# Packed constants, row-wise compression matmuls and an eighth weight slot in a fused transformer layer

## The chip, the cores and the metric

The kernel runs on the eight cores of one Trainium2 chip. Every core has its own TensorE (PE), VectorE (DVE), ScalarE (ACT), GpSimd (POOL) and SyncE (SP), and 16 DMA engines that serve all of its queues. Each core computes 32 of the 256 tokens and shares nothing with the others while it runs, so every core reads all the weights that it needs by itself. The metric is the device time of the slowest core: before the change the median of 3 runs is 793.68 us (792.96 to 795.58).

## The reference

One layer of a hybrid transformer, width 2048, 256 tokens, everything float32. Cut to its outline:

```python
h = x @ w_in
a_q, a_k, a_v, b_q, b_kv, b_g, m_q, merge = split(h)
o_a = diff_attention(a_q, a_k, a_v, lambda, subln, rel_bias)       # 8 heads, two softmaxes each
o_b = nsa_attention(b_q, b_kv, b_g, cmp_pe, cmp_w1, cmp_w2, rel_bias)
o_m = memory_attention(m_q, mem, w_mem_kv)                         # 4 heads over 256 memory rows
up = einsum('btnc,ncd->btnd', stack([o_a, o_b, o_m]), w_branch)
y = sum(sigmoid(merge) * up) @ w_out
x = layer_norm(ALPHA * x + y)
x = layer_norm(ALPHA * x + peer_ffn(x, w_q, sub_keys, u_tab, v_tab))
```

Two parts matter here. The compression inside `nsa_attention` takes windows of 32 tokens (a window every 16 tokens, 15 windows, 4 groups, keys and values):

```python
blk = raw[:, :, cidx] + pe                       # 15 windows x (32 tokens x 64 wide)
k_cmp or v_cmp = gelu(blk.reshape(..., 2048) @ w1) @ w2     # hidden width 256
```

`peer_ffn` picks 16 experts for each of 8 heads and each token out of 16384, and reads for each pick one row of 2048 floats from `u_tab` (dot product with the token) and one from `v_tab` (weighted sum).

## The kernel before

**The stream.** All the dense weights of a core are one stream of 176 blocks of 128 x 2048 floats (1 MiB). SP fetches them in the order of `STREAM` into a ring of `RING = 7` slots, `ring[n % RING]` (L343). From the eighth block on SP waits until the block that has the slot has been multiplied: `s_used` counts the multiplied blocks. PE multiplies them in the same order. "Light" blocks (helper `bands`, L610, and its like at L667 and L811) are multiplied with the core's own 32 tokens as the stationary operand, four matmuls side by side on four quarters of PE's columns. "Heavy" blocks (keys and values of all 256 tokens) are split by ACT (L388, `high`) and POOL (L360) in a high and a low part and multiplied three times (L648, L651). Nothing but the order of the program's lines sets the order of the work; every engine has a hand-written program with semaphores.

**The head.** SP issues four pieces of `x_t` (512 KB each, rows of 4 KB), then the core's own tokens `xq_t`, then the stream. ACT's queue issues thirteen transfers before ACT does any arithmetic: bias table, one-hot matrix, gate weights, identity, the memory (2 MB), and then eight constants, the last `in_iota`. PE's first wait is for `xq_t`, DVE's first product after the split of x waits for all eight constants.

**The compression.** Four blocks "cmp" hold `w1` of the keys (blocks 0 and 1) and of the values (2 and 3). At L801 each block is multiplied with 16 matmuls whose stationary operand is a 128 x 128 piece of the weights and whose moving operand is 60 window columns. The hidden values come out with the hidden index on the partitions, ACT applies gelu (L513 and after), and PE multiplies with `w2` (L825, L828).

**The experts.** POOL issues 64 gathers (L374), 32 from `u_tab` and 32 from `v_tab`, each of 128 rows of 8 KB (1 MB). Their places are `nest`: five spare pieces of memory and the ring's seven slots, so a gather waits for the one twelve before it, either for DVE's dot product (`s_dot`, L1228) or for PE's mix (`s_mixed`, L969). The descriptors of these gathers are written to an area in on-chip memory that the program reserves, 16384 bytes of each partition when nothing is said.

**The end.** After the last gather PE multiplies it, and the layer norm (L916 to L1162) and the store of 256 KB follow.

Of the kernel before, what the change touches and what calls it, by code (L numbers as in the profile page):

```python
# [28 lines left out]
ACT = mybir.ActivationFunctionType  # L29
AX = mybir.AxisListType  # L30

CORES = 8
# [27 lines left out]
RING = 7  # L60
# [32 lines left out]
SB = 53184  # L93
# [15 lines left out]

def rel_buckets():  # L110
# [8 lines left out]
def build(nc, x_t, xq_t, x_own, mem_t, stream, w_gate, tab, onehot, lam, subln, pe_cols, w2, keys_t,  # L119
          ln_params, identity, same_row, row_id, band_id, cmp_mask, iota16, u_tab, v_tab, out):  # L120
    ctx = ExitStack()
    with ctx:
# [55 lines left out]
        tab_sb = at(O_RAW + 1440, HEADS, BUCKETS + 1)  # L178
# [4 lines left out]
        hid_cmp = at(O_RAW, 2 * 2 * 64).rearrange("p (h k n) -> p h k n", h=2, k=2)  # L183

# [14 lines left out]
        xq = small(DC * ROWS).rearrange("p (c r) -> p c r", c=DC)  # L199
# [7 lines left out]
        ident, same = small(P), small(P)  # L207
        delta = small(ROWS)
        iota = small(TOPK)
        subln_sb = small(A_DV)  # L210
        pe_sb = small(32).rearrange("p (k l) -> p k l", k=2)
        cmask = small(2 * N_CMP).rearrange("p (k n) -> p k n", k=2)
        w2_sb = small(256).rearrange("p (k h n) -> p k h n", k=2, h=2)
# [19 lines left out]
        def scratch(n):  # L233
# [40 lines left out]
        s_xt = [sem(f"x_t_landed_{q}") for q in range(4)]  # L274
        s_xhi, s_xlo = sem("x_high_ready"), sem("x_low_ready")
        s_xq, s_first, s_const, s_mem, s_late = (sem(n) for n in (
            "own_x_t_landed", "first_constants_landed", "constants_landed", "memory_landed",
            "late_constants_landed"))
        s_fill, s_mask = sem("constants_filled"), sem("mask_bias_filled")
# [22 lines left out]
        s_pair, s_win, s_hid, s_w2, s_bd = (sem(n) for n in (  # L302
            "raw_paired", "windows_ready", "cmp_hidden_ready", "cmp_kv_ready", "cmp_kv_copied"))
# [74 lines left out]
        def _(act):  # L378
# [220 lines left out]
        def _(pe):  # L599
# [735 lines left out]
```

## Time and profile before

| | value |
|---|---|
| median of 3 runs | 793.68 us |
| the profiled execution | 791.09 us |
| its span, slowest core (core 2) | 789.3 us |
| spans of the eight cores | 782.9 to 789.3 us |
| PE, DVE, ACT, POOL busy | 62%, 20%, 14%, 28% |
| moved by DMA | 259.99 MB in 38305 packets, mean 329 GB/s |
| packets under 512 B | 4799 |

The span runs from the first to the last instruction of a core; the execution's own time is 1.8 us longer. A share of busy time is an average over the span. The DMA share of a stretch is the mean over the 16 DMA engines; it can come out a little above 1 in a short stretch, since a packet is booked where it starts. GB/s tells how much was moved meanwhile, so a stretch with a share near 1 and a low rate has slow packets, and one with a low share has engines without work.

### The profile page before, as it was taken

The numbers are of one execution on the slowest core, as the hardware profiler recorded it, in microseconds if no ns is written. First come the engines' busy times: TensorE is split into PE (matmuls) and PEld (weight loads), VectorE is DVE, ScalarE is ACT, GpSimd is POOL, SyncE is SP. The second block draws the span as 40 slices with busy tenths as digits, with TensorE's granted clock in tenths as the row PEclk, the third lists the DMA queues.
The fourth block names the chain that finished last, engine by engine and source line by source line (L and its number), as shares of the span: only waits on it lengthen the run. The fifth ranks groups of instructions, "written<-read, shape, count | busy, mean of one in ns | idle before, by whom it ended". The sixth has DMA issues, their size and how long they took to land.

```text
span 789.3 us, 7613 instructions; the slowest of 8 cores (782.9 to 789.3 us)
## 1 busy us (share of the span) xinstructions
PE 490.2 (62%) x3339; PEld 265.8 (34%) x3339; DVE 160.5 (20%) x274; ACT 112.7 (14%) x185; POOL 223.3 (28%) x127
## 2 busy tenths in 40 slices
PE   0268787987977987977969577566550000165664
PEld 0057565766754744545845211002210000000000
DVE  0210100010001061200322000001219997600001
ACT  0121312122212123111413101001001000000000
POOL 0042424244524222422222000000053887332300
PEclk9998889999999998988989756555755555555555
DMA  8999999999999999999999999999999999999995
GB/s 250 271 331 335 338 320 335 325 348 333 296 341 344 346 342 318 350 344 344 333 331 344 345 339 324 336 353 340 337 333 334 343 341 335 331 343 341 339 335 207
DMA packets 38305, 259.99 MB, mean 329 GB/s; under 512 B 4799, under 2 KB 6268, under 8 KB 7292
## 3 DMA queue, kind: packets, MB, share of 16 engines
q1 hardware_dynamic: 26208, 187.18, 70.7%
q0 software_dynamic: 9216, 67.11, 24.8%
q10 hardware_dynamic: 2848, 5.21, 2.2%
q8 instruction: 26, 0.43, 0.2%
q14 instruction: 7, 0.06, 0.0%
HBM read 259.20 MB, written 0.29 MB: 329 GB/s over the span
## 4 chain that ended last, share of the span: by engine, by line
DMA 59%; PE 26%; POOL 8%; ACT 2%; DVE 2%; issue 2%; SPq 0%; POOLq 0%; DVEq 0%; ACTq 0%
DMA raw_ring<-in_stream 42%; DMA main<-in_v_tab,work 9%; PE ps L651 7%; PE ps L648 6%; PE ps L610 5%; DMA work<-in_v_tab,work 4%; POOL low_ring L360 4%; DMA main<-in_u_tab,work 4%; POOL raw_ring L374 2%; PE ps L801 2%; ACT high_weights L388 2%; POOL main L374 2%; PE ps L953 1%; PE ps L730 1%; PE ps L625 1%
## 5 line engine op out<-in xcount | busy, mean ns | idle before, releaser
L360 POOL TENSOR_TENSOR low_ring<-raw_ring,high_weights 128x1024 fp32r<-128x1024 f32 x56 | 131.5, 2368 | 286.5 <-ACT high_weights L388 286.5
L610 PE MATMUL ps<-raw_ring,main 128*32 128x512 f32 x832 | 127.9, 721 | 39.2 <-DMA raw_ring<-in_stream 38.0
L651 PE MATMUL ps<-split_x,high_weights 128*128 128x256 f32 x512 | 107.9, 312 | 40.0 <-POOL low_ring L360 40.0
L651 PEld LDWEIGHTS ps<-split_x,high_weights 128*128 128x128 f32 x512 | 91.6, 219 | 53.5 <-issue 49.6
L969 PE MATMUL ps<-raw_ring,main 128*32 128x512 f32 x144 | 33.0, 1007 | 117.0 <-DVE main L1232 96.3
L388 ACT ACTIVATE high_weights<-raw_ring 128x1024 fp32r<-128x1024 f32 x56 | 56.5, 1050 | 278.4 <-DMA raw_ring<-in_stream 260.1
L651 PE MATMUL ps<-split_x,low_ring 128*128 128x256 f32 x256 | 79.0, 309 | 0.0
L648 PE MATMUL ps<-high_weights,split_x 128*128 128x512 f32 x192 | 61.7, 449 | 23.2 <-POOL low_ring L360 23.2
L374 POOL DMA_INDIRECT main<-in_u_tab,work x9 | 16.6, 1848 | 172.5 <-DVE work L1212 157.0
L610 PEld LDWEIGHTS ps<-raw_ring,main 128*32 128x32 f32 x832 | 21.8, 118 | 114.2 <-DMA raw_ring<-in_stream 80.1
L651 PEld LDWEIGHTS ps<-split_x,low_ring 128*128 128x128 f32 x256 | 56.0, 219 | 0.0
L648 PEld LDWEIGHTS ps<-high_weights,split_x 128*128 128x128 f32 x192 | 41.1, 219 | 38.7 <-POOL low_ring L360 14.9
L969 PEld LDWEIGHTS ps<-raw_ring,main 128*32 128x32 f32 x144 | 3.5, 136 | 145.2 <-DVE main L1232 96.8
L388 ACT ACTIVATE main<-ps 128x256 f32<-128x256 f32 (+5 forms) x63 | 24.6, 419 | 122.2 <-PE ps L625 38.2
L1228 DVE CUSTOM_DVE_ANT_0 main<-raw_ring,main 128x2048 f32<-128x2048 f32 x17 | 39.0, 2292 | 4.9 <-DMA raw_ring<-in_u_tab,work 3.0
L953 PE MATMUL ps<-raw_ring,main 128*32 128x256 f32 x256 | 24.6, 534 | 18.1 <-DMA raw_ring<-in_stream 18.1
L648 PE MATMUL ps<-low_ring,split_x 128*128 128x512 f32 x96 | 33.2, 431 | 0.0
L374 POOL DMA_INDIRECT raw_ring<-in_v_tab,work x18 | 22.9, 1273 | 30.8 <-PE ps L969 23.2
L1154 DVE SCALAR_TENSOR_TENSOR main<-main,ps 128x512 f32<-128x512 f32 x2 | 1.4, 686 | 143.3 <-PE ps L969 95.0
L374 POOL DMA_INDIRECT raw_ring<-in_u_tab,work x17 | 28.0, 1645 | 5.2 <-issue 4.9
L667 PE MATMUL ps<-raw_ring,main 128*32 128x256 f32 x128 | 9.7, 445 | 28.1 <-DMA raw_ring<-in_stream 28.1
L969 PE MATMUL ps<-main 128*32 128x512 f32 x72 | 17.3, 1053 | 8.5 <-DMA main<-in_v_tab,work 8.5
(175 smaller groups left out, 374.9 us busy)
## 6 DMA issues: line engine op xcount, KB each, us to landing
raw_ring<-in_stream SPq DMA_DIRECT2D x176, 1024.0 KB, 16.3
work<-in_x_t SPq DMA_DIRECT2D x4, 512.0 KB, 8.7
main<-in_mem_t ACTq DMA_DIRECT2D x1, 2048.0 KB, 21.0
main<-in_keys_t ACTq DMA_DIRECT2D x1, 1024.0 KB
main<-bias_rows ACTq DMA_DIRECT2D x4, 192.0 KB, 17.9
main<-in_w_gate ACTq DMA_DIRECT2D x1, 384.0 KB
raw_ring<-in_v_tab,work POOLq DMA_INDIRECT x18, 35.1
raw_ring<-in_u_tab,work POOLq DMA_INDIRECT x17, 25.7
```

The source lines that it names most:

```text
L360: pool.tensor_tensor(ring_lo[slot][:, part], ring[slot][:, part], w_hi[:, part].bitcast(F32), ALU.subtract).then_inc(s_split, 1)
L374: pool.indirect_dma_start(nest[m % NEST], None, table, bass.IndirectOffsetOnAxis(ap=pick_u[:, m % PICKS:m % PICKS + 1], axis=0)).then_inc( ...
L388: return act.activation(dst, src, ACT.Copy, **kw)
L610: last = pe.matmul(ps[ROWS * j:ROWS * (j + 1), bank, :], rows_t, w[:, BAND * j:BAND * (j + 1)], start=first, stop=final)
L625: last = pe.transpose(ps[:, bank, s * P:(s + 1) * P], src[:, s * P:(s + 1) * P], ident)
L648: last = pe.matmul(ps[:, 2 + t, :], x[:, 4 * (i % 4) + c, t * P:(t + 1) * P], w[:, c, :], start=first and i % 4 + c == 0, stop=final and i ...
L651: last = pe.matmul(ps[:, 2 + at_n % 2, 0:T], w[:, c, :], x[:, c, :], start=first and c == 0, stop=final and c == DC - 1)
L667: last = pe.matmul(ps[ROWS * j:ROWS * (j + 1), 4, 0:M_DH], xq[:, 2 * i + c, :], w[:, c, M_DH * j:M_DH * (j + 1)], start=i + c == 0, stop=i ...
L801: last = pe.matmul(ps[:, 6 + h, 64 * kv:64 * kv + 60], w[:, l, h * P:(h + 1) * P], windows[:, kv, 8 * (k % 2) + l, :], start=k % 2 + l == ...
L953: last = pe.matmul(ps[ROWS * j:ROWS * (j + 1), 1 + h, 0:T], rows_of[:, c % 4, c // 4, :], w[:, k, T * j:T * (j + 1)], start=c == 0, stop=c ...
L969: last = pe.matmul(ps[ROWS * j:ROWS * (j + 1), 0, :], spread[:, m, :], nest[g % NEST][:, BAND * j:BAND * (j + 1)], start=m == 0, stop=m == ...
L1228: dve.tensor_tensor_reduce(dot_out, nest[m % NEST], x_rep, 1.0, 0.0, ALU.mult, ALU.add, hidden[:, m:m + 1]).then_inc(s_dot, 1)
```

## The change

1. **Packed constants.** The core's own tokens and eight constants become one tensor `packed`, 1262 floats on each partition (631 KB), fetched by one transfer on SP's queue between x and the stream. Gate weights and lambda become one tensor (512 KB), one-hot matrix and bias table another. The two small tensors that were broadcast by the transfer itself are now stored repeated. ACT's queue issues 3 transfers at the start instead of 13, SP's 3 instead of 5: x comes in 2 pieces of 1 MB with rows of 8 KB. In all the bytes stay the same to within 5 KB.
2. **Token blocks as the stationary operand.** The four cmp blocks are cut differently: each holds a quarter of the rows for keys and values both. The stationary operand is now the 60 window columns, the moving one 256 hidden columns; the keys go to one half of PE's columns, the values to the other, 8 matmuls per block instead of 16. The hidden values come out with the windows on the partitions, so ACT applies gelu row-wise and PE transposes the result (4 transposes) and ACT copies it.
3. **Eighth slot.** `RING = 8`, 8192 bytes more of each partition. The room comes from the descriptor area of the gathers, which is set to `SCRATCH = 4096` bytes. `nest` grows to 13 places.

The core of the diff:

```diff
-RING = 7
+RING = 8
+SCRATCH = 4096
-SB = 53184
+SB = 53184 + HW
+PACKED_WIDTHS = {"xq": DC * ROWS, "identity": P, "same": P, "delta": ROWS, "iota": TOPK, "subln": A_DV, "pe": 32,
+                 "w2": 256, "cmask": 2 * N_CMP}
...
-            for q in range(4):
-                part = slice(q * 1024, (q + 1) * 1024)
+            for q in range(2):
+                part = slice(q * 2048, (q + 1) * 2048)
                 sp.dma_start(xt[:, part], x_t[:, part]).then_inc(s_xt[q], 16)
-            sp.dma_start(xq, xq_t).then_inc(s_xq, 16)
+            sp.dma_start(packed_sb, packed).then_inc(s_pack, 16)
...
-            act.dma_start(tab_sb[0:BUCKETS, :], tab).then_inc(s_first, 16)
-            for dst, src in ((onehot_sb, onehot), (wgate_sb, w_gate), (ident, identity)):
-                act.dma_start(dst, src).then_inc(s_first, 16)
+            act.dma_start(at(O_RAW, 1024), gate_lam).then_inc(s_gatelam, 16)
+            act.dma_start(at(O_RAW + 1152, BIAS_W + HEADS, BUCKETS + 1), onehot_tab).then_inc(s_table, 16)
             act.dma_start(memt, mem_t).then_inc(s_mem, 16)
-            for dst, src in ((lam_in, lam.to_broadcast([P, 256])), (subln_sb, subln.to_broadcast([P, A_DV])),
-                             (pe_sb, pe_cols), (cmask, cmp_mask), (w2_sb, w2), (same, same_row), (delta, row_id),
-                             (iota, iota16)):
-                act.dma_start(dst, src).then_inc(s_const, 16)
...
-            for h in range(2):
-                last = act.activation(hid_cmp[:, h, :, 0:60],
-                                      ps[:, 6 + h, 0:P].rearrange("p (k n) -> p k n", k=2)[:, :, 0:60],
-                                      ACT.Gelu_apprx_tanh)
-            last.then_inc(s_hid, 1)
+            for kv in range(2):
+                of = slice(64 * kv, 64 * kv + 60)
+                last = act.activation(hid_rows[of], ps[of, 6, 0:CMP_HIDDEN], ACT.Gelu_apprx_tanh)
+            last.then_inc(s_hrow, 1)
             nsa_exp(0)
+            act.wait_ge(s_hidt, 1)
+            copy(hid_cmp.rearrange("p h k n -> p k h n")[:, :, :, 0:60],
+                 ps[:, 6:8, 0:256].rearrange("p k (h n) -> p k h n", h=2)[:, :, :, 0:60]).then_inc(s_hid, 1)
             nsa_exp(1)
...
-                        w = landed(name, k).rearrange("p (l n) -> p l n", l=8)
-                        for l in range(8):
-                            for h in range(2):
-                                last = pe.matmul(ps[:, 6 + h, 64 * kv:64 * kv + 60], w[:, l, h * P:(h + 1) * P],
-                                                 windows[:, kv, 8 * (k % 2) + l, :], start=k % 2 + l == 0,
-                                                 stop=k % 2 == 1 and l == 7)
+                        w = landed(name, k).rearrange("p (v l n) -> p v l n", v=2, l=4)
+                        for l in range(4):
+                            for kv in range(2):
+                                last = pe.matmul(ps[64 * kv:64 * kv + 60, 6, 0:CMP_HIDDEN],
+                                                 windows[:, kv, 4 * k + l, :], w[:, kv, l, :], start=k + l == 0,
+                                                 stop=k == 3 and l == 3)
...
+                        if k == 2:
+                            pe.wait_ge(s_hrow, 1)
+                            for h in range(2):
+                                for kv in range(2):
+                                    of = slice(64 * kv, 64 * kv + 60)
+                                    last = pe.transpose(ps[:, 6 + kv, P * h:P * h + 60],
+                                                        hid_rows[of, h * P:(h + 1) * P], ident[of, of])
+                            last.then_inc(s_hidt, 1)
...
-    nc = bacc.Bacc("TRN2", target_bir_lowering=False, num_devices=CORES)
+    nc = bacc.Bacc("TRN2", target_bir_lowering=False, num_devices=CORES, dynamic_dma_scratch_size=SCRATCH)
```

On ACT's queue the start of the program reads so before (the names are the input tensors; `in_w` is `w2`):

```order
L390 DMA main<-in_tab 32x24
L392 DMA main<-in_onehot 33x288
L392 DMA main<-in_w_gate 128x768
L392 DMA main<-in_identity 128x128
L393 DMA main<-in_mem_t 128x4096
L397 DMA main<-in_lam 128x256
L397 DMA main<-in_subln 128x128
L397 DMA main<-in_pe_cols 128x32
L397 DMA main<-in_cmp_mask 128x30
L397 DMA main<-in_w 128x256
L397 DMA main<-in_same_row 128x128
L397 DMA main<-in_row_id 128x32
```

and so in the changed kernel:

```order
L402 DMA main<-in_gate_lam 128x1024
L403 DMA main<-in_onehot_tab 33x312
L404 DMA main<-in_mem_t 128x4096
L400 ACT_TABLE_LOAD
L400 ACTIVATE split_x<-work 128x1024 x4
```

Ten issues are gone from ACT's queue, and the memory's transfer moves from the fifth place to the third; ACT's first arithmetic stands right behind it.

On PE the stretch of the compression, between the value blocks 8 and 9 (L648, in the changed kernel L657), reads so before:

```order
L801 MATMUL ps<-main,raw_ring 128x60 x64
L779 MATMUL ps<-main 128x256 x4
L811 MATMUL ps<-raw_ring,main 32x256 x32
L825 MATMUL ps<-main 64x60 x2
L828 MATMUL ps<-main 15x64 x8
```

and so in the changed kernel:

```order
L809 MATMUL ps<-raw_ring,main 60x256 x32
L788 MATMUL ps<-main 128x256 x4
L827 MATMUL ps<-raw_ring,main 32x256 x16
L821 MATMUL ps<-main 128x60 x4
L827 MATMUL ps<-raw_ring,main 32x256 x16
L841 MATMUL ps<-main 64x60 x2
L844 MATMUL ps<-main 15x64 x8
```

64 matmuls on 60 columns become 32 on 256, and four transposes (L821) stand in the middle of the four wv_mem blocks that follow (L811, now L827).

## Rows read from the trace of the kernel before

**Rows 1.** Spans and granted clock of the cores
```profile
core 0: 788.7 us, clock 0.762
...
core 2: 789.3 us, clock 0.761
...
core 6: 787.7 us, clock 0.757
```

**Rows 2.** The page, the span in 40 slices: DMA share and rate
```profile
DMA  8999999999999999999999999999999999999995
GB/s 250 271 331 335 338 320 335 325 348 333 296 341 344 346 342 318 350 344 344 333 331 344 345 339 324 336 353 340 337 333 334 343 341 335 331 343 341 339 335 207
```

**Rows 3.** The page, DMA queues: packets, MB, share of 16 engines
```profile
q1 hardware_dynamic: 26208, 187.18, 70.7%
q0 software_dynamic: 9216, 67.11, 24.8%
```

**Rows 4.** Windows of core 2; columns: stretch, busy of engines, PE clock, DMA share, GB/s
```profile
0.00:2.00 2.00, 0.00 (x0) 0.00 (x0) 0.08 (x1) 0.00 (x0) 0.69 (x7) 1.00 0.10 23
2.00:10.00 8.00, 0.00 (x0) 0.00 (x0) 0.00 (x0) 0.00 (x0) 0.00 (x0) 1.00 0.95 239
...
0.00:50.00 50.00, 12.53 (x83) 8.23 (x84) 4.71 (x5) 7.18 (x7) 5.36 (x9) 1.00 0.93 275
50.00:784.00 734.00, 477.07 (x3256) 257.03 (x3254) 154.08 (x266) 104.47 (x175) 217.92 (x118) 0.75 0.99 335
```

**Rows 5.** Windows of core 6, the same columns
```profile
0.00:50.00 50.00, 16.89 (x128) 10.86 (x128) 5.19 (x6) 8.90 (x9) 5.94 (x10) 1.00 0.95 302
200.00:210.00 10.00, 8.48 (x72) 6.11 (x71) 1.29 (x2) 2.95 (x7) 4.65 (x2) 1.00 1.01 356
```

**Rows 6.** DMA issues of all lines: queue, count, KB each, us to landing
```profile
work<-in_x_t SPq DMA_DIRECT2D x4, 512.0 KB, 8.7
...
raw_ring<-in_v_tab,work POOLq DMA_INDIRECT x18, 35.1
...
out<-main SPq DMA_DIRECT2D x1, 256.0 KB, 2.0
...
main<-in_iota ACTq DMA_DIRECT2D x1, 8.0 KB, 46.5
```

**Rows 7.** Windows of core 2 around the stall, and at 370 us
```profile
200.00:202.00 2.00, 2.00 (x22) 1.27 (x24) 0.00 (x0) 0.81 (x1) 1.90 (x1) 1.00 0.30 119
202.00:204.00 2.00, 2.00 (x21) 0.56 (x14) 0.00 (x0) 0.52 (x2) 1.68 (x1) 1.00 0.81 172
200.00:210.00 10.00, 10.00 (x86) 7.59 (x88) 0.00 (x0) 1.33 (x2) 4.28 (x2) 1.00 0.85 279
370.00:380.00 10.00, 10.00 (x88) 9.86 (x87) 0.00 (x0) 0.00 (x0) 0.00 (x0) 1.00 0.99 343
```

**Rows 8.** Waits of SP's queue, 184 to 215 us
```profile
SPq L343 <- PE ps L651: 23.6, 3, 11.6
```

**Rows 9.** Chain of waits, 360 to 400 us: start, us, what
```profile
370.87 14.23 PE ps L801 x128
...
388.96 15.69 DMA raw_ring<-in_stream
```

**Rows 10.** Line L801 by itself, its matmuls: ns min/median/max
```profile
L801 PE MATMUL ps<-main,raw_ring x128: 213/275/275, 370.7 to 384.8; 128*128 128x60 f32 x128
```

**Rows 11.** POOL in order of time, the gathers
```profile
604.34 2.98 POOL L374 DMA_INDIRECT main<-in_u_tab,work  x1 [13.33 <-DVE work L1228]
607.62 2.13 POOL L374 DMA_INDIRECT main<-in_u_tab,work  x1 [0.30 <-issue]
```

**Rows 12.** Windows of core 2 while gathers run
```profile
604.00:669.00 65.00, 0.00 (x0) 0.00 (x0) 58.29 (x53) 0.00 (x0) 55.29 (x26) 0.50 0.99 339
```

**Rows 13.** Windows of core 2, the tail
```profile
782.00:789.30 7.30, 1.61 (x12) 0.80 (x4) 2.52 (x6) 1.08 (x3) 0.00 (x0) 0.64 0.10 36
```

**Rows 14.** Chain of waits, one slot of q_mem
```profile
64.01 1.04 PE ps L667 x16
```

More of the change, by code:

```diff
@@ L107 @@
 O_MISC = O_BIAS + QUADS * T
+PACKED_WIDTHS = {"xq": DC * ROWS, "identity": P, "same": P, "delta": ROWS, "iota": TOPK, "subln": A_DV, "pe": 32,
+                 "w2": 256, "cmask": 2 * N_CMP}
+PACKED = sum(PACKED_WIDTHS.values())
 def rel_buckets():
@@ L116, in rel_buckets, with build @@
     return np.where(n < half, n, np.minimum(large, BUCKETS - 1))
-def build(nc, x_t, xq_t, x_own, mem_t, stream, w_gate, tab, onehot, lam, subln, pe_cols, w2, keys_t,
-          ln_params, identity, same_row, row_id, band_id, cmp_mask, iota16, u_tab, v_tab, out):
+def build(nc, x_t, packed, x_own, mem_t, stream, gate_lam, onehot_tab, keys_t, ln_params, band_id, u_tab, v_tab, out):
     ctx = ExitStack()
@@ L197, in small, with from_pack @@
             return at(off, n, height)
-        xq = small(DC * ROWS).rearrange("p (c r) -> p c r", c=DC)
+        packed_sb = small(PACKED)
+        inside = [0]
+        def from_pack(n):
+            first = inside[0]
+            inside[0] += PACKED_WIDTHS[n]
+            return packed_sb[:, first:inside[0]]
+        xq = from_pack("xq").rearrange("p (c r) -> p c r", c=DC)
+        ident, same, delta, iota, subln_sb = (from_pack(n) for n in ("identity", "same", "delta", "iota", "subln"))
+        pe_sb = from_pack("pe").rearrange("p (k l) -> p k l", k=2)
+        w2_sb = from_pack("w2").rearrange("p (k h n) -> p k h n", k=2, h=2)
+        cmask = from_pack("cmask").rearrange("p (k n) -> p k n", k=2)
         qt_mem = small(T).rearrange("p (s r) -> p s r", s=2)
@@ L273, in build @@
         s_hi, s_split, s_half = sem("weights_high_ready"), sem("weight_halves_split"), sem("first_halves_multiplied")
[L274 removed]
+        s_xt = [sem(f"x_t_landed_{q}") for q in range(2)]
         s_xhi, s_xlo = sem("x_high_ready"), sem("x_low_ready")
[L276 to L277 removed]
+        s_pack, s_gatelam, s_table, s_mem, s_late = (sem(n) for n in (
+            "own_x_and_constants_landed", "gate_weights_and_lambda_landed", "bias_table_landed", "memory_landed",
             "late_constants_landed"))
[L279 removed]
+        s_fill = sem("constants_filled")
         s_rows, s_rowc, s_rowd, s_bias = (sem(n) for n in (
@@ L1271 @@
                              row_chunks(w_in[:, av][:, 0:512]), row_chunks(w_in[:, av][:, 512:1024])]),
-        "cmp": np.concatenate([row_chunks(a["cmp_w1"][0, k]) for k in range(2)]),
+        "cmp": a["cmp_w1"][0].reshape(2, 4, 4, P, CMP_HIDDEN).transpose(1, 3, 0, 2, 4).reshape(4, P, HW),
         "wv_mem": row_chunks(mem_kv[:, 1024:2048]),
@@ L1316 @@
         own = x[tokens]
+        pieces = {**constants, "xq": rows_to_parts(own.T),
+                  "cmask": np.broadcast_to(mask, (BANDS, ROWS, 2, N_CMP))}
+        masked = np.full((1, HEADS), NEG, np.float32)
         m = {
-            "xq_t": rows_to_parts(own.T), "x_own": own.reshape(ROWS, BANDS, BAND).transpose(1, 0, 2).reshape(P, BAND),
-            "onehot": onehot, "cmp_mask": np.broadcast_to(mask, (BANDS, ROWS, 2, N_CMP)).reshape(P, 2, N_CMP),
+            "packed": np.concatenate([pieces[n].reshape(P, w) for n, w in PACKED_WIDTHS.items()], axis=1),
+            "x_own": own.reshape(ROWS, BANDS, BAND).transpose(1, 0, 2).reshape(P, BAND),
+            "onehot_tab": np.concatenate([onehot, np.concatenate([a["rel_bias"], masked])], axis=1),
         }
         maps.append({**shared, **{k: np.ascontiguousarray(val) for k, val in m.items()}})
-    names = ["x_t", "xq_t", "x_own", "mem_t", "stream", "w_gate", "tab", "onehot", "lam", "subln", "pe_cols",
-             "w2", "keys_t", "ln_params", "identity", "same_row", "row_id", "band_id", "cmp_mask", "iota16", "u_tab",
-             "v_tab"]
-    nc = bacc.Bacc("TRN2", target_bir_lowering=False, num_devices=CORES)
+    names = ["x_t", "packed", "x_own", "mem_t", "stream", "gate_lam", "onehot_tab", "keys_t", "ln_params", "band_id",
+             "u_tab", "v_tab"]
+    nc = bacc.Bacc("TRN2", target_bir_lowering=False, num_devices=CORES, dynamic_dma_scratch_size=SCRATCH)
     args = [nc.dram_tensor(f"in_{k}", maps[0][k].shape, mybir.dt.from_np(maps[0][k].dtype), kind="ExternalInput").ap()
```

47 lines of the change are left out of this document (22 added, 25 removed).

## The prediction, made before the changed kernel was run

> **What bounds the kernel now.** I read the spans of the cores first: the time is that of the slowest, core 2 at 789.3 us, and five others stand within two or three microseconds of it [rows 1]. Then the page's slices: the DMA line is at 8 in the first, at 9 in all that follow up to the last, while the rate runs from 250 GB/s in the first slice over 271 to some 340 [rows 2]. So the 16 DMA engines never stop between the first microseconds and the tail, and this is a kernel bound by its bytes: 259.99 MB, of which the stream's queue takes 70.7% of the engines' time and the gathers 24.8% [rows 3]. Windows give the rate: 335 GB/s from 50 to 784 us at a DMA share of 0.99, but 275 GB/s in the first 50 us [rows 4]. The chain of waits is not the view to go by here: it alternates between PE and the stream, since SP refills a slot when PE is done with it, but as long as the DMA share stays at 0.99, a faster PE only makes a slot wait longer in the queue. A change can win in three ways: fewer bytes (there are none fewer), faster packets, and no stretch in which the engines lack work.
>
> By the Trainium skill (DMA: Bandwidth & Descriptors, Specifications) the memory gives a core some 358 GB/s when both cores of a pair stream. That fits 335 at a share of 0.99 [rows 4]: the eighth slot cannot lift the plateau by much. The sum below does not use the 358.
>
> **The change part by part.** The sum is made against the profiled execution, 791.09 us, with its span of 789.3 us; the median is 2.6 us above it, and I add those 2.6 at the end.
>
> *The head.* Core 2 moves 275 x 50 = 13.75 MB in 50 us; at 335 GB/s that takes 41.0 us, so 9.0 us are lost there [rows 4]. Of these 1.9 belong to the first two microseconds (23 GB/s), in which nothing can flow yet; they stay. 2.3 us are lost from 2 to 10 us (8 us at 239 GB/s are 5.7 us' worth), when only rows of 4 KB and smaller flow: x_t is fetched in 4 pieces of 512 KB. The other 4.8 us lie between 10 and 50 us, when ACT's queue has its small transfers under way beside the stream; the last of them, 8 KB, lands 46.5 us after its issue [rows 6]. The change gives x rows of 8 KB, as the stream has, and takes out the ten extra issues on ACT's queue. What that gives back is between nothing (the loss comes from eight cores starting at once, or from the memory's 2 MB beside the stream, which both stay) and all but the start, 7.1 us. I take two thirds, nearer to the upper end, since both causes that the change removes lie where the loss lies: 4.7 us on core 2. On core 6 the head moves 302 x 50 = 15.1 MB, 45.1 us' worth [rows 5], so 4.9 us are lost and at most 3.0 to be had; two thirds are 2.0.
>
> The Trainium skill (same page, Anatomy of one DMA) puts the fixed cost of one transfer at about 2 us; by that rule twelve fewer would be 24 us if they stood one behind the other. They don't: the share in the head is 0.93 [rows 4], and the whole loss there is 9.0 us. The row decides, and the sum goes without the rule.
>
> *The eighth slot.* In the head it changes nothing: SP has seven blocks queued behind x by then and the first lands late, so the engines don't lack work for want of a slot. Later there is one stretch on core 2 where they do. SP waits 11.6 us for PE to finish a heavy block [rows 8], and the queue runs dry: the share falls to 0.30 and 0.81 from 200 to 204 us, and the ten microseconds move 2.79 MB, which is 8.3 us' worth, 1.7 us lost [rows 7]. One more slot holds 1 MiB, 3.1 us of transfer at 335 GB/s, more than the dry time of about 2.3 us, so this stall goes: 1.7 us on core 2. Core 6 has none: it moves 356 GB/s in that window [rows 5]. Everywhere else the ring is never empty and the slot is worth nothing between 0 and, if deeper queues lift the plateau by 1 GB/s of 335, 2.2 us.
>
> *The compression.* PE has 128 matmul records (64 matmuls) of 275 ns there [rows 10], 14.23 us in the chain [rows 9]. After it has 64 records with 256 moving columns. The nearest row is q_mem's at the same clock: 16 records with 256 columns take 1.04 us with four side by side [rows 10, 14], 0.26 us for a record by itself. With two side by side, 64 x 0.13 = 8.3 us; if the halves don't overlap, 64 x 0.26 = 16.6 us. So PE gains 5.9 us or loses 2.4; I take 8.3, since the four quarters do overlap. In either case the time doesn't move: from 370 to 380 us, with PE busy without a gap, the DMA share is 0.99 at 343 GB/s [rows 7], and after the stretch the chain waits 15.69 us for the stream again [rows 9]. The added hand-offs (gelu, four transposes, a copy on ACT that stands behind the first nsa exponentials, and PE's wait for it with the rest of the stream's matmuls behind it) are some 2 us at most; the slots that PE then frees late are covered by seven that are full. If that cover were gone, they'd cost those 2 us.
>
> *x in two pieces, constants behind one wait.* PE's first matmul now waits for 631 KB instead of 256 KB, 1.1 us more at 335 GB/s; the ring is full meanwhile and its DMAs run. ACT starts its split at the landing of the first half instead of behind thirteen issues. Both at nothing, hidden by the same full queue.
>
> *The descriptor area.* It is a quarter of what it was. Before, all 64 gathers ran with a DMA share of 0.99 [rows 12], so at 16384 bytes nothing waited visibly; POOL issues a gather in 2.13 us plus 0.30 [rows 11], against 3.1 us that its 1 MB takes, so there is 0.7 us to spare each time. How much the smaller area holds no row says. Bounds: nothing, if it holds the 13 gathers in flight; otherwise POOL waits for older ones to finish. I take nothing, since each gather has 9216 / 64 / 16 = 9 packets for each DMA engine [rows 3], a small number, and 13 of them are 117.
>
> *Sum.* Core 2: 789.3 - 4.7 - 1.7 = 782.9. Core 6: 787.7 - 2.0 = 785.7. Core 0 stands at 788.7 [rows 1] and must gain 3.0 us not to be the slowest; I take its head and its stall to be like core 2's. The slowest is then core 6, 3.6 us less than core 2 before. 791.09 - 3.6 = 787.5; with the 2.6 us, 790.1 us. What comes last now is the same plateau and the tail of 7.3 us, in which the DMA share is 0.10 [rows 13] and which nothing here touches.
>
> **The rivals.** *A: the head's loss is not the small transfers'.* If eight cores starting together and the memory beside the stream make it, only the stall goes. Then core 0's 788.7 is the slowest [rows 1], 0.6 us less: 793.1 us. For it: from 2 to 10 us the share is 0.95 at 239 GB/s, when the stream has not begun and hardly any of the constants flow, so there is a slowness that packing does not explain. Against it: the loss between 10 and 50 us lasts just as long as the small transfers do.
>
> *B: the smaller descriptor area makes POOL wait, and it is slower.* Place: the gathers, from 576 us on. If a quarter of the area holds a quarter of the 64 gathers, POOL comes to its end three times, and if it then lets the queue run empty, the engines lack work each time for one issue, 2.13 us [rows 11], and one short way, 2.0 us from issue to landing as the last store has [rows 6]: 4.1 us. Three are 12.4 us: 790.1 + 12.4 = 802.5 us. It decides from the first such wait on: one gives 794.2 us. Against it: a wait for the oldest gather alone costs nothing, since a gather lands 35.1 us after its issue [rows 6] and a dozen are queued; it has to wait for nearly all.
>
> By the Trainium skill (Perfetto Trace Analysis, the part on a DMA issued by GpSimd) the descriptor buffer can fill up while descriptors are written. By the estimate of 28 gathers above there would be two ends, 798.3 us. No row of this kernel shows a full one.
>
> *C: the change doesn't do what it says for the ring*: PE is late by more than one slot in a stretch that I take as covered, or the slot is taken up at once. Then the stall stays and the slowest is core 2 with the head's gain, 784.6, still below core 6's 785.7; the time is as forecast, so this has no case of its own.
>
> **How the numbers follow.** Forecast, 790.1 us: 0.55, with some gains beyond it. A, 793.1: 0.22. B, 794 and up: 0.14. The rest, 0.09, is a slower or equal kernel for a reason that I don't see. The bound between no change and a change is 0.3%, 2.4 us: 791.3 and 796.1. Of the forecast's and the gains' cases nearly all lie below 791.3; a part of A lies there too; the part of B with one wait is within 0.3%. Faster 0.60, same 0.25, slower 0.15. Range: the lower end is all of the head on core 6 (1.0 more) and the plateau's 2.2, 786.9; the upper is B with one wait, 794.2, and a little for the spread of the runs: 794.7. The forecast's own range is 787 to 791.3.
>
> **What would show it.** Right: in the first 50 us rates above 300 GB/s on all cores, the loss in them halved; no window near 200 us with a low share; line L809 in about 8.3 us; 335 GB/s on the plateau as before; POOL's issues 2.13 us in the gathers and the share 0.99 there. Wrong: a head at the old rates (A); a gather of POOL that lasts several microseconds, or a gap in the DMA share at a regular distance after 576 us (B); a plateau rate that differs by more than 1 GB/s, which I have taken as fixed and which weighs 2.2 us for each.

## The result

The changed kernel takes 788.35 us (median of 4 runs, 787.87 to 788.92). The kernel before, with one more run on the same occasion, has 794.63 us (792.96 to 796.18). The ratio is 0.9933 with a 95% interval of 0.9908 to 0.9957: it is faster by 0.7%. The forecast was 790.1 us. Two further sets of runs of the changed kernel, on two chips, gave 0.9875 [0.9822, 0.9928], beside runs of the kernel before from 789 to 803 us, and 0.9942 [0.9917, 0.9968]. The last, 785.54 against 789.47 us, is the firmest: some 4 us. In some executions the cores of one die show a lower granted clock and take longer, whatever the kernel, so where means over dies stand below, they are of the dies on which every core's clock is at least 0.74.

The profiled execution of after has 788.92 us; its slowest core is core 7. The spans, which answer to [rows 1]:

```profile
core 0: 786.8 us, clock 0.753
...
core 2: 782.8 us, clock 0.750
...
core 6: 784.3 us, clock 0.743
core 7: 787.1 us, clock 0.747
```

Core 2 has fallen from 789.3 to 782.8 us, core 6 from 787.7 to 784.3, and another core is the last. The page's slices and queues, which answer to [rows 2] and [rows 3]:

```profile
DMA  8999999999999999999989999999999999999994
GB/s 266 341 341 341 321 327 341 336 341 342 330 345 337 343 331 341 337 341 336 332 276 343 339 347 344 324 344 345 341 318 334 345 343 341 336 337 341 341 328 177
DMA packets 36673, 259.99 MB, mean 330 GB/s; under 512 B 4063, under 2 KB 4892, under 8 KB 5404
...
q1 hardware_dynamic: 25920, 187.57, 70.3%
q0 software_dynamic: 9216, 67.11, 25.0%
q10 hardware_dynamic: 1504, 4.82, 2.0%
```

The second slice is at 341 GB/s where it was at 271, and the bytes are the same 259.99 MB in 1632 packets fewer. There is a new low slice, the 21st at 276 GB/s, and that is told of below. The windows of the head, core 2 and then core 6, answer to [rows 4] and [rows 5]; the last two columns are the DMA share and GB/s:

```profile
2.00:10.00 8.00, 0.00 (x0) 0.00 (x0) 0.00 (x0) 2.11 (x2) 0.00 (x0) 1.00 1.02 287
10.00:20.00 10.00, 0.00 (x0) 0.00 (x0) 2.39 (x3) 2.30 (x4) 0.00 (x0) 1.00 0.95 300
20.00:40.00 20.00, 8.78 (x54) 4.47 (x55) 2.75 (x7) 2.88 (x3) 4.67 (x2) 1.00 1.00 348
0.00:50.00 50.00, 16.82 (x135) 10.79 (x136) 5.14 (x9) 9.57 (x10) 8.68 (x11) 1.00 0.96 313
```

```profile
0.00:50.00 50.00, 16.47 (x132) 10.44 (x133) 5.15 (x9) 9.56 (x10) 8.30 (x11) 1.00 0.96 316
```

In the first 50 us core 2 moves 313 GB/s instead of 275, core 6 316 instead of 302. From 20 to 40 us, where core 2 had 266 and 276, it has 348. On all eight cores the mean rate of the first 50 us goes from 292 to 312 GB/s. That is 1.0 MB more in 50 us, 3.0 us at 335 GB/s. Core 2 was the worst case before: over the eight cores the mean from 20 to 40 us goes from 303 to 344 GB/s, from 2 to 10 us from 240 to 275, and from 10 to 20 us it falls from 328 to 313.

The queues of core 2 from 20 to 40 us, before and then after (packets, MB, share of the engines), tell where the time went:

```profile
q1 hardware_dynamic: 673, 4.93, 84.7%
q10 hardware_dynamic: 663, 0.48, 10.2%
```

```profile
q1 hardware_dynamic: 963, 6.96, 100.3%
```

Before, the small transfers (q10, ScalarE's queue) took a tenth of the engines' time for 0.48 MB. The stream beside them (q1) needed more time for each byte as well: 84.7% of the time for 4.93 MB are some 450 ns for a packet of 8 KB, 100.3% for 6.96 MB are some 378 ns. The slower stream packets are the larger part: at 378 ns the stream would have moved 5.9 MB in its share, 0.9 MB more.

### The profile page after: what moved, and what is told of

It is laid out like the page before. It is cut to its first block, busy times and chain, and to the rows that moved or that the text cites. A ratio compares the mean times of both kernels' runs of the same rounds, so it can differ in the third digit from the quotient of the medians.

```text
span 787.1 us, 7481 instructions; the slowest of 8 cores (782.8 to 787.1 us)
## 1 busy us (share of the span) xinstructions
PE 489.8 (62%) x3279; PEld 258.0 (33%) x3279; DVE 153.8 (20%) x273; ACT 113.7 (14%) x186; POOL 221.7 (28%) x127
## 2 busy tenths in 40 slices
DMA packets 36673, 259.99 MB, mean 330 GB/s; under 512 B 4063, under 2 KB 4892, under 8 KB 5404
## 4 chain that ended last, share of the span: by engine, by line
DMA 66%; PE 21%; POOL 6%; ACT 2%; DVE 2%; issue 1%; SPq 0%; POOLq 0%; ACTq 0%
DMA raw_ring<-in_stream 48%; DMA raw_ring<-in_v_tab,work 14%; PE ps L660 8%; PE ps L657 6%; DMA raw_ring<-in_u_tab,work 4%; POOL low_ring L372 4%; PE ps L619 3%; ACT high_weights L400 2%; POOL raw_ring L386 2%; PE ps L827 1%; PE ps L739 1%; POOL main L386 1%; PE ps L984 1%; DVE main L1241 1%; POOL work L386 1%
## 5 line engine op out<-in xcount | busy, mean ns | idle before, releaser
L619 PE MATMUL ps<-raw_ring,main 128*32 128x512 f32 x832 | 129.0, 725 | 39.3 <-DMA raw_ring<-in_stream 38.1
L660 PE MATMUL ps<-split_x,high_weights 128*128 128x256 f32 x512 | 110.1, 316 | 33.4 <-POOL low_ring L372 33.1
L984 PE MATMUL ps<-raw_ring,main 128*32 128x512 f32 x176 | 41.6, 1037 | 122.8 <-DVE main L1245 99.1
L660 PEld LDWEIGHTS ps<-split_x,high_weights 128*128 128x128 f32 x512 | 93.3, 223 | 47.1 <-issue 45.4
L657 PE MATMUL ps<-high_weights,split_x 128*128 128x512 f32 x192 | 60.6, 442 | 28.0 <-POOL low_ring L372 28.0
L657 PEld LDWEIGHTS ps<-high_weights,split_x 128*128 128x128 f32 x192 | 40.4, 216 | 42.7 <-issue 19.1
L400 ACT ACTIVATE main<-ps 128x256 f32<-128x256 f32 (+4 forms) x64 | 24.9, 420 | 120.1 <-PE ps L634 36.4
L386 POOL DMA_INDIRECT raw_ring<-in_v_tab,work x22 | 25.2, 1146 | 39.9 <-PE ps L984 28.4
L657 PE MATMUL ps<-low_ring,split_x 128*128 128x512 f32 x96 | 32.8, 426 | 0.0
```

What stands on the lines that cost most here:

```text
L386: pool.indirect_dma_start(nest[m % NEST], None, table, bass.IndirectOffsetOnAxis(ap=pick_u[:, m % PICKS:m % PICKS + 1], axis=0)).then_inc( ...
L400: return act.activation(dst, src, ACT.Copy, **kw)
L619: last = pe.matmul(ps[ROWS * j:ROWS * (j + 1), bank, :], rows_t, w[:, BAND * j:BAND * (j + 1)], start=first, stop=final)
L657: last = pe.matmul(ps[:, 2 + t, :], x[:, 4 * (i % 4) + c, t * P:(t + 1) * P], w[:, c, :], start=first and i % 4 + c == 0, stop=final and i ...
L660: last = pe.matmul(ps[:, 2 + at_n % 2, 0:T], w[:, c, :], x[:, c, :], start=first and c == 0, stop=final and c == DC - 1)
L984: last = pe.matmul(ps[ROWS * j:ROWS * (j + 1), 0, :], spread[:, m, :], nest[g % NEST][:, BAND * j:BAND * (j + 1)], start=m == 0, stop=m == ...
```

## Experiments

All comparisons take kernels of one set, run on the same chip. Two numbers are given for each: the median of the slowest core's time, and where it helps the mean over all cores' spans, which scatters less.

**Which part carries the gain: packed constants alone.** The ring has 7 slots, the area 16384 bytes, the compression is the old one; of the change only the head is in.

```diff
-RING = 8
-SCRATCH = 4096
-SB = 53184 + HW
+RING = 7
+SCRATCH = 16384
+SB = 53184
```

(and the compression as in the kernel before)

> The packed constants and x in two pieces alone; ring of 7, area of 16384 bytes, compression as before. Theory (the head is the gain): the first 50 us go from 275-304 GB/s to 308-316 on every core as in the changed kernel, and with it the whole gain or more, 5 to 7 us less than before (ratio 0.992). Rival 1 (head and slot share the gain): 3 to 4 us. Rival 2 (the head's gain is given back later on the plateau or in a dry spot before the gathers): under 2 us although the head is fast.

It gave a ratio of 0.9967 [0.9916, 1.0018], which by itself settles nothing. So it was run again with the changed kernel beside it:

> The packed constants and x in two pieces alone, once more, on the chip of the changed kernel, since the first comparison left an interval of 1%. Theory now (the head is all of the gain): the same time as the changed kernel within 0.7 us, 4 to 6 us less than before. Rival (slot or compression carry a part): 1.5 us or more above the changed kernel.

Ratio 0.9952 [0.9915, 0.9990], 786.46 us against 785.54 for the changed kernel beside it and 789.47 for the one before; the mean over the cores' spans is 781.7 us for packed alone, 781.5 for the whole change, 784.6 for before. So the head by itself gives all of the gain that can be told: 2.9 of 3.1 us by the mean over the cores. That is less than the 4 to 6 us that I expected. By the medians it stands 0.9 us above the changed kernel, by the means 0.2.

The means over dies settle what the medians leave open, in this kernel's first set too, in which the other two parts stand as well. The span of a core, averaged over 7 to 58 such dies, in us, with half its 95% interval:

| | set of the three parts | set with the changed kernel |
|---|---|---|
| before | 785.5 (0.3) | 784.3 (0.2) |
| packed constants alone | 782.4 (0.5) | 781.5 (0.5) |
| slot and small area alone | 785.7 (0.7) | |
| compression alone | 785.7 (0.3) | |
| the whole change | | 781.4 (0.3) |

The head gives 3.0 and 2.8 us, the whole change 2.9, and neither slot nor compression gives or costs anything beyond the intervals.

**The slot and the small area alone.**

```diff
-RING = 7
+RING = 8
+SCRATCH = 4096
-SB = 53184
+SB = 53184 + HW
...
+    nc = bacc.Bacc("TRN2", target_bir_lowering=False, num_devices=CORES, dynamic_dma_scratch_size=SCRATCH)
```

> The eighth slot and the area of 4096 bytes alone, head and compression as before. Theory: no dry stretch near 200 us on any core (cores 0, 2 and 7 had one of 1 to 1.7 us), the head at the old rates, the time 0 to 1.5 us less (ratio 0.998 to 1.000), since in most executions another core is the slowest. Rival 1: a deeper queue lifts the plateau, 2 us or more less. Rival 2: the small area makes GpSimd wait in the gathers: slower by 4 us or more, a gather issue of several us.

Ratio 0.9982 [0.9946, 1.0018]: no gain that can be told. In the trace the stall goes and another low stretch comes. Core 2 before and then in this kernel, at 200 us and where the gathers begin; columns as above:

```profile
200.00:210.00 10.00, 10.00 (x86) 7.59 (x88) 0.00 (x0) 1.33 (x2) 4.28 (x2) 1.00 0.85 279
570.00:580.00 10.00, 4.98 (x48) 1.60 (x48) 5.58 (x18) 0.00 (x0) 2.97 (x3) 0.62 1.00 331
```

```profile
200.00:210.00 10.00, 10.00 (x85) 7.45 (x87) 0.00 (x0) 1.95 (x3) 4.57 (x2) 1.00 0.94 315
570.00:580.00 10.00, 7.31 (x64) 2.18 (x56) 8.24 (x34) 0.00 (x0) 0.96 (x1) 0.50 0.80 290
```

The stall of [rows 7] is nearly gone: 0.94 instead of 0.85. In its place the engines lack work from 570 to 580 us, a share of 0.80 instead of 1.00. With eight slots this low share shows on all eight cores of this run (0.72 to 0.94), with seven on hardly one (0.92 to 1.00 before, 0.90 to 1.02 in the two profiles of packed constants alone). There the stream ends and the first gather is not yet issued. That some DMA engines run farther ahead of the others when one more block is queued, and so come to the stream's end sooner, would explain it; it is argued, not shown. The slot took away one stretch of low share, and another came at 570 us.

**The compression alone.** The head and the ring as before.

```diff
-                        for l in range(8):
-                            for h in range(2):
+                        for l in range(4):
+                            for kv in range(2):
+                                last = pe.matmul(ps[64 * kv:64 * kv + 60, 6, 0:CMP_HIDDEN],
```

(with gelu, transposes and the cut of the blocks as in the change)

> The compression with window columns as the stationary operand alone, the ring of 7 and the head as before. Theory (the new wait costs): PE needs 7.1 us instead of 14.2 for the four blocks but then waits some 10 us for ScalarE's gelu, which stands behind the split of a block that lands later; with seven slots only, the queue runs dry near 395 us on most cores, 2 to 3 us, and the time is 1 to 3 us more than before. Rival (the wait is covered): DMA share at 0.99 there and no change, within 1 us.

Ratio 0.9961 [0.9926, 0.9996]; its own median is 791.46 us. The lowest run of before has 788.94 us, this kernel's 789.81, the changed kernel's 786.55. By the means over dies it is level with the kernel before, 785.7 against 785.5 us, so a loss of 1 to 3 us on every core, which I expected, is out, and no gain can be told. Near 400 us the share fell below 0.9 on two of its cores only, where I expected most. What the trace does show is the wait. Line L821 are the transposes, in the changed kernel itself, with the four blocks ahead of them (L809):

```profile
367.74 7.12 PE L809 MATMUL ps<-raw_ring,main 128*60 128x256 f32 x64
...
387.98 0.47 PE L821 MATMUL ps<-main 60*128 60x60 f32 x4 [10.18 <-ACT main L523]
```

```profile
396.00:400.00 4.00, 4.00 (x31) 2.87 (x33) 0.00 (x0) 0.59 (x1) 0.00 (x0) 1.00 0.72 289
400.00:404.00 4.00, 3.96 (x65) 2.54 (x57) 0.49 (x3) 1.80 (x3) 3.46 (x2) 1.00 0.72 238
```

These lines are of core 7. PE needs 7.12 us for what took 14.23 [rows 9], and then stands idle for 10.18 us until ScalarE's gelu (9.71 to 11.92 us on the eight cores). ScalarE had nothing to do meanwhile but to wait for the landing of value block 9, whose split stands ahead of the gelu in its program. With two of the four wv_mem blocks behind the waiting transposes, the ring fills up, and from 396 to 404 us the DMA share is 0.72 (0.86 in the mean of the eight cores). In the run of the compression alone the same wait took 7.41 to 10.56 us on the eight cores.

**Taking that wait away.** ScalarE's split of block 9 goes behind the gelu.

```diff
             merge_gate(2, 0)
-            high(25)
...
             nsa_exp(1)
+            high(25)
```

> The changed kernel with ScalarE's split of value block 9 placed behind the gelu, the copy of the transposed hidden values and the second nsa exponentials, instead of ahead of them. Theory (the new wait dries the queue near 400 us): PE's 10 us wait for the gelu goes to under 2 us, no stretch from 390 to 410 us under 0.9 DMA share, and 1 to 2 us less than the changed kernel. Rival (the time lost there is made up before the gathers, where the engines wait for the first picks anyway): the wait goes, the time stays within 0.7 us.

The transposes now start without a wait, and near 400 us the queue is full. Core 4 of this run:

```profile
373.28 0.33 PE L821 MATMUL ps<-main 60*128 60x60 f32 x4
```

```profile
396.00:400.00 4.00, 2.10 (x5) 1.46 (x6) 2.47 (x3) 1.82 (x5) 3.85 (x2) 0.63 0.96 348
400.00:404.00 4.00, 4.00 (x11) 3.14 (x10) 1.42 (x4) 0.00 (x0) 0.83 (x1) 0.51 1.00 352
570.00:580.00 10.00, 6.26 (x66) 2.30 (x66) 1.22 (x8) 1.97 (x4) 7.06 (x8) 0.67 0.83 256
```

But the time is 787.16 us, no less than that of the changed kernel with a larger area beside it in the set (786.00), and by the mean over the cores 0.8 us more. So the wait went and no time came back, as the rival said, though not within the 0.7 us that it gave. The engines lack work near 575 us instead (0.83, and 0.82 in the mean of the eight cores, against 0.87 with the larger area).

**Taking that dry stretch away as well.** PE computes the first half's key scores right behind wq0, not behind two blocks of wq1.

```diff
-                    if h and i == 0:
-                        peer_queries_t(0)
-                    if h and i == 1:
-                        key_scores(0)
-            peer_queries_t(1)
-            key_scores(1)
+                peer_queries_t(h)
+                key_scores(h)
```

> The changed kernel with PE's transposes and key scores of the first expert half right behind block 7 of wq0, instead of behind blocks 0 and 1 of wq1. Theory (the stream ends before the first gather is issued, so the engines run dry near 572 to 578 us on six of eight cores): the first gather is issued some 5 us earlier, the dry spot goes, 1 to 2 us less than the changed kernel. Rival (the dry spot is small since the last stream blocks are still under way): no change, within 0.7 us.

Ratio 0.9936 [0.9907, 0.9964], 785.88 us. The first gather is issued at 563.8 to 568.6 us on the eight cores instead of 570.1 to 575.5 in the changed kernel's profile, and the dry stretch is gone. Core 0 at the gathers' start and at the end, and then core 1, which shares its memory, at the end:

```profile
570.00:580.00 10.00, 2.67 (x24) 0.59 (x16) 0.00 (x0) 0.00 (x0) 5.95 (x7) 0.50 1.00 340
764.00:766.00 2.00, 1.52 (x8) 0.20 (x8) 0.00 (x0) 0.00 (x0) 0.00 (x0) 0.50 1.02 315
766.00:768.00 2.00, 0.48 (x8) 0.07 (x8) 0.00 (x0) 0.00 (x0) 0.00 (x0) 0.50 0.70 250
768.00:770.00 2.00, 1.87 (x8) 0.13 (x8) 0.00 (x0) 0.00 (x0) 0.00 (x0) 0.50 0.13 53
```

```profile
764.00:766.00 2.00, 1.87 (x8) 0.20 (x8) 0.00 (x0) 0.00 (x0) 0.00 (x0) 0.50 1.00 328
766.00:768.00 2.00, 0.66 (x8) 0.20 (x8) 0.00 (x0) 0.00 (x0) 0.00 (x0) 0.50 0.92 283
768.00:770.00 2.00, 1.34 (x8) 0.00 (x0) 0.00 (x0) 0.00 (x0) 0.00 (x0) 0.50 0.99 418
770.00:772.00 2.00, 1.68 (x8) 0.20 (x8) 0.00 (x0) 0.00 (x0) 0.00 (x0) 0.50 0.27 115
```

Still the time is that of the larger-area kernel, 785.88 against 786.00, and the mean over the cores is 781.8 us for both. The rows show two things that bear on why.

The first is the neighbour. When core 0 has hardly any bytes left to move (0.13 from 768 us on), core 1 goes from 283 to 418 GB/s. The two share something that gives some 340 GB/s to each when both ask and over 400 to one alone. The changed kernel has the same in the middle of its work, in the dry stretch near 400 us, core 0 and then core 1:

```profile
400.00:404.00 4.00, 4.00 (x68) 2.24 (x66) 0.00 (x0) 1.82 (x2) 3.07 (x2) 1.00 0.51 141
```

```profile
400.00:404.00 4.00, 3.96 (x34) 3.00 (x26) 2.31 (x9) 0.91 (x3) 2.57 (x2) 1.00 1.00 414
```

So a part of what one core doesn't take in a dry stretch its neighbour does take: 74 GB/s more, where core 0 took some 200 less.

The second is the end. The last gather's transfer on core 0, with the larger area and then with the early scores (start and duration, from the chain of waits):

```profile
732.48 38.35 DMA raw_ring<-in_v_tab,work
```

```profile
735.87 36.87 DMA raw_ring<-in_v_tab,work
```

It lands at 770.83 and 772.73 us. With the early scores core 0's share falls to 0.70 from 766 us on and to 0.13 from 768, and its last bytes still come 5 us later. The trace has 16 landings for each gather, one for each DMA engine. In the mean of the eight cores the first of the 16 has its part of the last gather done at 770.5 us with the larger area and the last at 773.3; with the early scores it is 767.9 and 773.3. So filling the dry stretch did bring most engines to their end sooner, and the slowest not at all, and the end waits for the slowest. A mean share of 0.8 near 575 us is then in part DMA engines that are done beside others that still have work, and such a stretch costs no time. That filling it gave nothing is measured, and so is where the engines ended; how much of the low share is of this kind and how much the neighbour made good is not. Both moves together:

> Both moves. Theory: the engines are dry neither near 400 nor near 575 us, 2 to 4 us less than the changed kernel, ratio to the kernel before 0.988 to 0.991. Rival: the pair of cores shares its memory's rate, so what one core loses in a dry spot the other gets, and filling them yields under 1 us together.

Ratio 0.9949 [0.9924, 0.9973], 786.26 us: again no less. The 16 engines end the last gather at 767.8 us (the first) and 773.3 (the last), as with the early scores alone. The first theory is wrong, and the rival's forecast of under 1 us holds: the dry stretches cost next to nothing in time (the first theory's 2 to 4 us are outside what the sets leave). The rival's reason, the shared memory, is not shown to be the whole of it.

By the Trainium skill (DMA: Bandwidth & Descriptors, Specifications) two cores share a memory stack of 716 GB/s, and the way into on-chip memory allows a core 435 GB/s. The trace agrees: twice some 340 GB/s in the plateau, and 418 GB/s for a core alone. One window of 2 us shows 438 GB/s (in the last section), at a share of 1.04, where packets are booked by their start.

**The descriptor area.** Twice the change's 4096 bytes, and then a quarter of them.

```diff
-SCRATCH = 4096
+SCRATCH = 8192
```

> The changed kernel with a descriptor area of 8192 bytes instead of 4096. Theory (13 gathers fit in 4096): same time as the changed kernel within 0.7 us, same issue times of the gathers. Rival (the area's end costs something each time): 1 us or more less.

Ratio 0.9946 [0.9925, 0.9967]; the mean over the cores, 781.8 us, is that of the set's kernel with the early scores (781.8) and 0.8 below that with the late split. The changed kernel itself was not in this set, so it tells no more than that nothing large hangs on it.

```diff
-SCRATCH = 4096
+SCRATCH = 1024
```

> The changed kernel with a descriptor area of 1024 bytes. Rival B of the prediction (the queue is emptied at the area's end): 9 such ends of 4.1 us, 30 us or more above it. Rival 3 (an area this small isn't the limit, one gather needs less): issues of 0.94 and 2.1 us as before.

Ratio 0.9935 [0.9905, 0.9964], 785.04 us, beside 785.54 for the changed kernel. GpSimd in order of time, core 7, the end of the first gathers; in brackets the idle time ahead of each:

```profile
577.31 0.94 POOL L386 DMA_INDIRECT raw_ring<-in_u_tab,work  x1 [0.27 <-issue]
578.51 0.95 POOL L386 DMA_INDIRECT raw_ring<-in_u_tab,work  x1 [0.27 <-issue]
580.76 0.93 POOL L386 DMA_INDIRECT raw_ring<-in_u_tab,work  x1 [1.30 <-issue]
584.31 0.94 POOL L386 DMA_INDIRECT raw_ring<-in_u_tab,work  x1 [2.62 <-issue]
587.78 0.94 POOL L386 DMA_INDIRECT raw_ring<-in_u_tab,work  x1 [2.54 <-issue]
```

```profile
DMA to landing us min/median/max: 7.1/21.0/22.4
```

The first eight gathers go out 1.2 us apart; from 580.76 us on each waits until an older one has made room, about one per 3.3 us, which is the pace at which 1 MB lands. They land a median of 21.0 us after their issue, not 36.9 as on core 7 of the changed kernel: about seven are under way.
**x in four pieces again.** Constants packed, x as before in rows of 4 KB.

```diff
-            for q in range(2):
-                part = slice(q * 2048, (q + 1) * 2048)
+            for q in range(4):
+                part = slice(q * 1024, (q + 1) * 1024)
                 sp.dma_start(xt[:, part], x_t[:, part]).then_inc(s_xt[q], 16)
```

> The changed kernel with x fetched in four pieces of 512 KB with rows of 4 KB, as before, constants packed. Theory (most of the head's loss was that of the small transfers on ScalarE's queue): from 20 to 40 us the rates stay at 340 and above, from 2 to 10 us they fall from some 275 to 245 GB/s, and the time is 0.5 to 1 us more than the changed kernel. Rival (the rows of 4 KB were the loss): 2 us or more.

Ratio 0.9942 [0.9911, 0.9974], 786.15 us against 785.54; the mean over the cores is 0.3 us more, within the scatter. Core 2 from 20 to 40 us:

```profile
2.00:10.00 8.00, 0.00 (x0) 0.00 (x0) 0.43 (x1) 2.34 (x2) 0.00 (x0) 1.00 0.95 274
20.00:40.00 20.00, 8.48 (x52) 4.20 (x53) 2.78 (x7) 3.06 (x3) 4.67 (x2) 1.00 1.01 345
```

It has 345 GB/s there with x in four pieces too. Over the eight cores the mean from 2 to 10 us is 256 GB/s, between before's 240 and the changed kernel's 275. So the size of x's pieces is worth some half a microsecond at most, and the gain is that of packing the small tensors. Packing did several things at once: ten transfers fewer on ScalarE's queue, rows of 64 to 1024 bytes gone into rows of 5048, and the bytes moved to SP's queue ahead of the stream. Which of these gives the gain no run here tells.

The changed kernel stood in two of the sets as the yardstick:

> The changed kernel itself once more, on the chip of the three others: ratio 0.993 by both theories; it is the yardstick for the parts. If the parts add up, e1 + e2 + e3 give its 6 us.

> The changed kernel on the chip of the three others, as the yardstick: ratio to before 0.993.

They gave 0.9875 [0.9822, 0.9928] and 0.9942 [0.9917, 0.9968]. The parts add up to 0.991 in the first of these sets (0.9967, 0.9982 and 0.9961), against 0.9875 for the whole, with intervals of 0.4 to 0.5% on each, too wide for such a sum to decide; in the second the head alone has the whole within 0.9 us. By the means over dies slot and compression carry nothing, to within some 0.8 and 0.5 us.

## Why the prediction was right, and where a step was not

- **What bounds it: right.** The DMA share is 0.98 to 0.99 on the plateau before and after, and no experiment that freed PE, ScalarE or the queue made the time less.
- **The head: right, and nearly in size.** I took two thirds of what could be had, 4.7 us on core 2 and 2.0 on core 6. At 313 GB/s core 2 moves 15.65 MB in 50 us, 46.7 us' worth: it loses 3.3 us where it lost 9.0, so 5.7 came back. Core 6 loses 2.8 instead of 4.9: 2.1. The split of the loss was wrong: I counted the rows of 4 KB with the causes that go, and x in four pieces cost some half a microsecond at most. The loss lay with the small transfers, for the most part as slower packets of the stream beside them. The 2 us for one transfer that I quoted from the Trainium skill (DMA: Bandwidth & Descriptors, Anatomy of one DMA) stand there for transfers that GpSimd issues, and these were on other queues; the sum did not use them.
- **The eighth slot: the stall went, the 1.7 us did not come.** The step "this stall goes: 1.7 us on core 2" took a low share on one core for lost time. With the slot the share is low elsewhere (0.80 from 570 to 580 us), a neighbour uses a part of what a dry core leaves, and the end goes by the slowest of the 16 engines. So my sentence that everywhere else the ring is never empty does not hold with the change in. The slot alone gave 0.9982 with an interval that includes 1, and 785.7 against 785.5 us by the means over dies. It did not count in the forecast, since core 6 had no stall.
- **The compression on PE: right.** 8.3 us forecast, 7.12 measured. The halves run side by side.
- **The added wait: wrong in size.** The step "some 2 us at most" looked at the durations of the new instructions and not at what stands ahead of the gelu on ScalarE: a split that waits for value block 9, which stands 5 blocks behind the last cmp block in the stream. PE stood for 10.18 us on core 7, and the seven full slots did not cover it: the share fell to 0.72 for 8 us. It cost no time that the experiments can tell, but for a reason that I did not have, and which is open between the two told of above, the neighbour and the slowest engine.
- **The descriptor area: right, nothing,** and rival B is out: even at a quarter of the size GpSimd waits for the oldest gather alone. Its issues have a median of 2.17 us in the changed kernel, 2.13 before.
- **Rival A** is out: the head's rate did rise, on every core. What spoke for it stays in part: from 2 to 10 us the changed kernel still has only 275 GB/s in the mean of the cores.
- **The sum** came to 3.6 us less. The firmest set has 3.9 us (785.54 against 789.47), with an interval of 2.5 to 6.6; the first set has 6.3 us, beside runs of before that reach from 792.96 to 796.18. That 3.6 lies so near to 3.9 is partly luck. The slowest core was to be core 6 with 785.7 us; it was core 7 with 787.1, which I had not worked out, and core 0, which was to gain 3.0 us, gained 1.9. The profiled execution fell by 2.2 us only. Core 2 came out at 782.8 for a forecast of 782.9, with 1 us more from the head and nothing to be told from the slot; in the four runs of the changed kernel it has 781.6 to 786.6, so one core's span in one execution can't bear out such a sum. What the means bear out is its main term: the head, some 3 us.

## What to carry to other kernels

In a kernel that is bound by its bytes, look for the stretch in which the rate is low while the DMA engines are busy, before looking for stretches where they lack work; here small transfers beside a bulk stream cost 3 us of its rate, and packing them gave the whole gain. A stretch in which the mean DMA share is low is not yet lost time: the slowest engine may still have work there, and a neighbour on the same memory may take a part of the rate. Before filling one, look when the last engine ends, not when the mean share falls. Where a wait is added, read what stands ahead of the awaited instruction on its own engine, not how long the new instructions take.

## What the runs showed of the hardware

- A core whose neighbour has nearly finished moves 418 GB/s (the kernel with early scores, core 1), against some 335 to 345 with both running. In the kernel before, core 2 has 414 and 438 GB/s in its last full windows, when core 3, whose span is 6.4 us shorter, moves nothing:

```profile
774.00:776.00 2.00, 1.84 (x8) 0.20 (x8) 0.00 (x0) 0.00 (x0) 0.00 (x0) 0.50 0.98 414
776.00:778.00 2.00, 1.45 (x12) 0.20 (x8) 0.00 (x0) 0.00 (x0) 0.00 (x0) 0.50 1.04 438
```

- Small transfers on a second queue (up to 128 KB each, rows of 64 to 1024 bytes, some 0.5 MB in all), beside the stream's blocks of 1 MB, went with a low rate for 20 us: 266 and 276 GB/s on core 2 and 303 in the mean of the eight cores, against 348 and 344 with them packed into one transfer, at a share of 0.90 and more in both. On core 2 the stream's packets of 8 KB took some 450 ns beside them and 378 without.
- The 16 DMA engines of a core do not end together. In the changed kernel with the larger area the parts of the last gather end 2.8 us apart (first to last, mean of the eight cores), and where the engines had no dry stretch near 575 us, 5.4 and 5.5 us apart, with the last at the same 773.3 us.
- A descriptor area of 1024 bytes carries 64 gathers of 1 MB in the same time as one of 4096 bytes (785.04 and 785.54 us), and GpSimd's waits in it cost nothing.
